# A decoder layer on eight cores: queue orders, PSUM banks, a barrier and the opening loads rearranged in one change

### Which function is being tuned?

```
m = max(max(s), sink);  p = exp(s - m)
w = p / (sum(p) + exp(sink - m))
```

### What does the change do?

It has seven parts. None changes what is computed.

1. `pt` uses bank 5 for the first half and bank 0 for the second, with a semaphore each; `e_tr` moves from bank 0 to bank 6.
2. Orders within a mixer slot. TensorE: `wo(p-1,1)` goes behind `pool_mm(p)`. ScalarE: the copy of PT[1] goes between the exponentials of the first half's two banks; `g_sq(p-1,1)` behind those of the second half; `sink_exp` to the slot's end. VectorE: PT[0] and mixT are copied between the two first scores; the pooled differences go ahead of attention (one of them behind `f_mean`); the mean of the output and z go behind mix_in, z behind `a_evac` and `a_mean`. GpSimd: `f_pow` first, then the sink difference, `g_pow`, `a_pow`, the store, the denominators' sum, and then the trailing sums.
3. The negated maximum is two `tensor_scalar` of one column; the sink difference and the denominators' sum move from VectorE to GpSimd.
4. The opening: the seven constants go to ScalarE's DMA queue; w_in and the x blocks alternate on SP's; the mask loads earlier; TensorE transposes blocks 0 to 4 ahead of block 0's matmuls, and VectorE's order follows.
5. The barrier has four drains, without GpSimd's; GpSimd still waits for it.
6. FFN, ScalarE: the taps of gate and value are separate; the gelu of j - 1 stands between them.
7. FFN, tail and norm in halves: sums of squares in steps 1 and 2, mean in 3, power and the two scalings in 4 and 5, store in 6; the next window's square in 16, mean in 17, power in 18, scaling in 18 and 19.

```diff
-    nc.gpsimd.drain().then_inc(s.bar, 1)
-    nc.scalar.wait_ge(s.bar, 5 * n)
+    nc.scalar.wait_ge(s.bar, 4 * n)
...
+PTBS = (PTB, TRB)
...
-        wait_bank(claim(PTB, s.pt_sb, 2 * p + half + 1))
+        wait_bank(claim(PTBS[half], s.pt0_sb if half == 0 else s.pt1_sb, p + 1))
...
-        wait_bank(claim(TRB, s.mixT, p + 1))
+        wait_bank(claim(PVB, s.mixT, p + 1))
...
-        if p > 0:
-            wo(p - 1, 1)
         if p + 1 < NSLOT:
             qk(p + 1, 1)
         pool_mm(p)
+        if p > 0:
+            wo(p - 1, 1)
...
+    act.dma_start(out=t.b_kvu[:], in_=d.b_in[:, 512:1280].partition_broadcast(128)).then_inc(s.d_const, 16)
...
-            exps(p + 1, 0, (0, 1))
+            exps(p + 1, 0, (0,))
         pt_evac(p)
+        if p + 1 < NSLOT:
+            exps(p + 1, 0, (1,))
...
-        dve.scalar_tensor_tensor(out=t.nm[p % 2][:, h:h + 2], in0=t.mx[p % 2][:, h:h + 2], scalar=-1.0, in1=t.nsink[:, h:h + 2],
-                                 op0=ALU.mult, op1=ALU.min).then_inc(s.scores, 1)
+        dve.tensor_scalar(out=t.nm[p % 2][:, h:h + 1], in0=t.mx[p % 2][:, h:h + 1], scalar1=-1.0, scalar2=t.nsink[:, h:h + 1],
+                          op0=ALU.mult, op1=ALU.min)
+        dve.tensor_scalar(out=t.nm[p % 2][:, h + 1:h + 2], in0=t.mx[p % 2][:, h + 1:h + 2], scalar1=-1.0, scalar2=t.nsink[:, h + 1:h + 2],
+                          op0=ALU.mult, op1=ALU.min).then_inc(s.scores, 1)
...
-        attn(p)
-        sample(p)
         if sn is not None and bi == 2:
             diff(sn, 0)
         if sn is not None and bi == 3:
             diff(sn, 1)
-            diff(sn, 2)
-        if p > 0:
-            g_mean(p - 1)
+        attn(p)
+        sample(p)
         if p + 1 < NSLOT:
             score(p + 1, 1, 0)
             score(p + 1, 1, 1)
-            sink_diff(p + 1)
         f_mean(p)
-        if p > 0:
-            z_out(p - 1)
+        if sn is not None and bi == 3:
+            diff(sn, 2)
         mix_in_attn(p)
         part(1)
+        if p > 0:
+            g_mean(p - 1)
         if norm_of_slot(p) is not None:
             a_evac(norm_of_slot(p))
         if norm_after_slot(p) is not None:
             a_mean(norm_after_slot(p))
+        if p > 0:
+            z_out(p - 1)
...
+    def den_sum(p):
+
+        pool.wait_ge(s.probs, 8 * p + 8)
+        pool.wait_ge(s.es, p + 1)
+        pool.tensor_tensor(out=t.den[p % 2][:], in0=t.den[p % 2][:], in1=t.es[p % 2][:], op=ALU.add).then_inc(s.den, 1)
...
+        f_pow(p)
+        if p + 1 < NSLOT:
+            sink_diff(p + 1)
         if p > 0:
             g_pow(p - 1)
-        f_pow(p)
+        if norm_after_slot(p) is not None:
+            a_pow(norm_after_slot(p))
         if p > 0:
             store(p - 1)
-        if norm_after_slot(p) is not None:
-            a_pow(norm_after_slot(p))
+        if p + 1 < NSLOT:
+            den_sum(p + 1)
...
             if j < NJ:
-                first_tap(w, j)
+                first_tap(w, j, 0)
             if j > 0:
                 gelu(w, j - 1)
-            if j == 1 and w > 0:
-                tail_sq(4 * w - 1)
+            if j < NJ:
+                first_tap(w, j, 1)
+            if j in (1, 2) and w > 0:
+                tail_sq(4 * w - 1, j - 1)
...
-            if j == 1 and w > 0:
-                tail(4 * w - 1)
-            if j == 18 and w < LAST:
-                norm_scale(4 * w + 4)
+            if j == 3 and w > 0:
+                tail_mean(4 * w - 1)
+            if j in (4, 5) and w > 0:
+                tail_scale(4 * w - 1, j - 4)
+            if j == 17 and w < LAST:
+                norm_mean(4 * w + 4)
+            if j in (18, 19) and w < LAST:
+                norm_scale(4 * w + 4, 512 * (j - 18), 512 * (j - 17))
```

More of the change, by code:

```diff
@@ L680, in mix_pe @@
     pe.wait_ge(s.ident_ready, 1)
-    a_tr(0)
-    a_tr(1)
+    for a in range(5):
+        a_tr(a)
     pe.wait_ge(s.win, 16)
@@ L808, in pt_evac @@
             act.wait_ge(s.pv, p)
-        act.copy(out=t.PT[1][:], in_=bank_bf(t, PTB)).then_inc(s.pt_sb, 1)
+        act.copy(out=t.PT[1][:], in_=bank_bf(t, TRB)).then_inc(s.pt1_sb, 1)
     def f_sq_attn(p):
@@ L1207, in mix_dve @@
             score(p + 1, 0, 0)
-            score(p + 1, 0, 1)
         pt_evac(p)
@@ L1211, in mix_dve @@
             mixT(p - 1)
+        if p + 1 < NSLOT:
+            score(p + 1, 0, 1)
         if norm_of_slot(p) is not None:
@@ L1342, in mix_pool @@
     pool.wait_ge(s.mhalf, 1)
-    for a in range(2):
-        a_pow(a)
-    pool.dma_start(out=t.B[:], in_=d.c_bias.rearrange("p (h k) -> p h k", h=8)).then_inc(s.d_bias, 16)
-    for a in range(2, 5):
+    for a in range(5):
         a_pow(a)
@@ L1356, in mix_pool @@
     a_pow(7)
+    sink_diff(0)
+    den_sum(0)
     a_pow(8)
@@ L1659, in gelu, with tail_sq @@
         act.activation(out=c, in_=c, func=AF.Gelu_apprx_tanh).then_inc(s.gelu, 1)
-    def tail_sq(n):
+    def tail_sq(n, half):
         M = tail_rows(n)
-        if n >= 2:
+        if half == 0 and n >= 2:
             act.wait_ge(s.d_y[n % 2], 16 * (n // 2))
-        else:
+        elif half == 0:
             act.wait_ge(s.d_z[n % 2], z_dmas(NSLOT - 1 - (NSLOT - 1 - n) % 2))
-        for half in range(2):
-            act.wait_ge(s.dn_mm, 2 * n + half + 1)
-            act.activation(out=t.ytmp[n % 2][0:M, half * 512:(half + 1) * 512], in_=bank(t, tail_banks(n)[half])[0:M, :],
-                           func=AF.Square, accum_out=t.ssq2[4 + n % 4][0:M, half:half + 1]).then_inc(s.t_sq, 1)
+        act.wait_ge(s.dn_mm, 2 * n + half + 1)
+        act.activation(out=t.ytmp[n % 2][0:M, half * 512:(half + 1) * 512], in_=bank(t, tail_banks(n)[half])[0:M, :],
+                       func=AF.Square, accum_out=t.ssq2[4 + n % 4][0:M, half:half + 1]).then_inc(s.t_sq, 1)
     for w in range(NWIN):
@@ L1696, in ffn_act @@
             if i < 3:
-                tail_sq(4 * w + i)
-    tail_sq(MINI - 1)
-    tail_sq(MINI)
+                for half in range(2):
+                    tail_sq(4 * w + i, half)
+    for n in (MINI - 1, MINI):
+        for half in range(2):
+            tail_sq(n, half)
 def mini_bank(t, m, hv):
@@ L1743, in tail, with tail_scale @@
         mean_sq(dve, t, s, st, t.stat[4 + n % 4][0:M, 0:1], q[0:M, 2:3], D, s.t_ms)
+    def tail_scale(n, half):
+        M = tail_rows(n)
         dve.wait_ge(s.t_rstd, n + 1)
-        for half in range(2):
-            dve.scalar_tensor_tensor(out=y[0:M, half * 512:(half + 1) * 512], in0=bank(t, tail_banks(n)[half])[0:M, :],
-                                     scalar=t.stat[4 + n % 4][0:M, 2:3], in1=t.g_post_ffn_bc[0:M, half * 512:(half + 1) * 512],
-                                     op0=ALU.mult, op1=ALU.mult).then_inc(s.t_y, 1)
+        dve.scalar_tensor_tensor(out=t.ytmp[n % 2][0:M, half * 512:(half + 1) * 512], in0=bank(t, tail_banks(n)[half])[0:M, :],
+                                 scalar=t.stat[4 + n % 4][0:M, 2:3], in1=t.g_post_ffn_bc[0:M, half * 512:(half + 1) * 512],
+                                 op0=ALU.mult, op1=ALU.mult).then_inc(s.t_y, 1)
+    def tail(n):
+        tail_mean(n)
+        tail_scale(n, 0)
+        tail_scale(n, 1)
     def mini_conv(m, hv):
```

157 lines of the change are left out of this document (74 added, 83 removed).

### What did one profiled run look like?

The page is one execution under the profiler, slowest core; times in us unless marked ns, Lnnn a source line. Parts: engine busy times, 40 slices in busy tenths (PEclk is TensorE's granted clock), DMA queues, the critical chain, the costliest instruction groups (busy, mean ns, idle before and its releaser), DMA issues.

```text
span 1605.5 us, 27723 instructions; the slowest of 8 cores (1585.0 to 1605.5 us)
## 1 busy us (share of the span) xinstructions
PE 1431.0 (89%) x8546; PEld 706.3 (44%) x8546; DVE 1006.2 (63%) x1861; ACT 788.4 (49%) x1795; POOL 513.0 (32%) x553
## 2 busy tenths in 40 slices
PE   3468988788889766999999999999999999999998
PEld 2234545444444432444444444444444444444453
DVE  3367676677777743764764754755755765755771
ACT  1347666677677542543543543543543543543531
POOL 1144333254444422332332332332332332332321
PEclk9779999899899877999999999999999999999999
DMA  7598342466763456953023022022022022024004
GB/s 224 163 218 211 70 103 48 138 132 119 151 107 61 62 88 122 183 100 67 1 46 61 1 53 53 1 52 54 1 53 53 1 53 53 1 44 57 1 2 66
DMA packets 46496, 123.39 MB, mean 77 GB/s; under 512 B 13601, under 2 KB 23039, under 8 KB 46032
## 3 DMA queue, kind: packets, MB, share of 16 engines
q0 software_dynamic: 21584, 53.84, 22.6%
q1 hardware_dynamic: 24548, 67.68, 14.3%
q10 hardware_dynamic: 220, 0.09, 0.0%
HBM read 104.99 MB, written 54.24 MB: 99 GB/s over the span
## 4 chain that ended last, share of the span: by engine, by line
PE 42%; DVE 18%; issue 15%; ACT 13%; POOL 7%; DMA 2%; SPq 1%; POOLq 1%; DVEq 1%; ACTq 0%
PE ps L1584 19%; PE ps L1568 8%; DVE cc L1732 7%; ACT cc L1652 6%; POOL a_sb L1844 6%; PE ps L612 4%; DVE mx L982 4%; PE ps L513 3%; ACT cc L1659 2%; PE ps L562 2%; DVE z L1051 1%; ACT z L837 1%; DMA g_post_mix_bc<-g_post_mix 1%; ACT xb L768 1%; DVE xT L959 1%
## 5 line engine op out<-in xcount | busy, mean ns | idle before, releaser
L1732 DVE SCALAR_TENSOR_TENSOR cc<-ps,cwb,cc 128x510 f32<-128x510 f32 x704 | 480.4, 744 | 193.9 <-ACT cc L1652 193.8
L1568 PE MATMUL ps<-xT,W_up 128*128 128x512 bf16 x2176 | 483.6, 380 | 27.5 <-DVE cc L1732 26.4
L1652 ACT ACTIVATE cc<-ps,cwb 128x510 f32<-128x510 f32 x352 | 256.6, 773 | 365.4 <-POOL a_sb L1844 244.6
L1844 POOL TENSOR_TENSOR a_sb<-cc,cc 128x510 bf16<-128x510 f32 x176 | 225.7, 1283 | 444.8 <-ACT cc L1659 416.5
L1568 PEld LDWEIGHTS ps<-xT,W_up 128*128 128x128 bf16 x2176 | 206.9, 98 | 301.8 <-issue 68.9
L1584 PE MATMUL ps<-W_dn,a_sb 128*128 128x512 bf16 (+1 forms) x1408 | 308.6, 379 | 0.0
L1584 PEld LDWEIGHTS ps<-W_dn,a_sb 128*128 128x128 bf16 (+1 forms) x1408 | 149.6, 107 | 146.5 <-issue 1.5
L1262 POOL TENSOR_TENSOR stat<-stat,mhalf 128x1 f32<-128x1 f32 (+1 forms) x103 | 69.7, 677 | 340.7 <-DVE stat L411 340.2
L798 ACT ACTIVATE P<-ps,nm 128x256 bf16<-128x256 f32 (+2 forms) x264 | 119.6, 463 | 97.8 <-DVE nm L984 67.7
L513 PE MATMUL ps<-xT,W_in 128*128 128x512 bf16 x576 | 152.5, 414 | 0.9 <-DVE xT L959 0.9
L1568 PE MATMUL ps<-xT,W_in 128*128 128x512 bf16 x640 | 141.8, 379 | 1.0 <-DVE cc L1732 1.0
(11 more groups left out here) (204 smaller groups left out, 1458.9 us busy)
## 6 DMA issues: line engine op xcount, KB each, us to landing
y_prompt<-z POOLq DMA_DIRECT2D x56, 512.0 KB, 5.8
x<-xp SPq DMA_DIRECT2D x32, 512.0 KB, 5.9
x_in<-y_prompt SPq DMA_DIRECT2D x28, 512.0 KB, 3.9
W_up<-w_up POOLq DMA_DIRECT2D x16, 384.0 KB, 7.3
W_dn<-w_down POOLq DMA_DIRECT2D x2, 2816.0 KB, 60.7
W_up<-w_in SPq DMA_DIRECT2D x8, 640.0 KB, 6.6
W_up<-w_o SPq DMA_DIRECT2D x8, 512.0 KB, 5.4
y_prompt<-z POOLq DMA_DIRECT2D x8, 504.0 KB, 5.5
```

The lines of the kernel that those rows point to most:

```text
L1568: ins = pe.matmul(out=bank(t, bk), lhsT=up_weights(t, hv, j, c), rhs=t.x1nT[:, c, :], start=(c == 0), stop=(c == 7))
L1652: act.activation(out=t.cc[k % 2][hv][:, 0:WOUT], in_=bank(t, GV[k % 2][hv])[:, 2:512], func=AF.Identity, bias=t.cwb[:, ch, 3:4], scale=t.c ...
L1732: dve.scalar_tensor_tensor(out=c, in0=bank(t, GV[k % 2][hv])[:, i:i + WOUT], scalar=t.cwb[:, hv * NJ + j, i:i + 1], in1=c, op0=ALU.mult, o ...
L1844: pool.tensor_tensor(out=t.a_sb[:, j, 0:WOUT], in0=c[0][:, 0:WOUT], in1=c[1][:, 0:WOUT], op=ALU.mult).then_inc(s.a_mul, 1)
```

### What were the times without the change?

| | |
|---|---|
| time, median of 3 runs | 1607.95 us (1605.8 to 1608.91) |
| the profiled execution | 1606.55 us, its span 1605.5 us (core 2, the slowest) |
| spans of the 8 cores | 1585.0 to 1605.5 us |
| mean granted clock of TensorE, by core | 0.955 to 0.970 |
| busy on core 2: PE, DVE, ACT, POOL | 1431.0, 1006.2, 788.4, 513.0 us |
| chain that ended last: PE, DVE, issue, ACT, POOL | 42, 18, 15, 13, 7% |

### Did it help?

Run time went down by 3.0%.

The change made the kernel faster: the ratio to the kernel before is 0.970, with an interval of 0.967 to 0.973, and 0.966 (0.960 to 0.973) when it was timed again; that is some 50 us off 1607, where 74.9 were forecast and 1533 us. Its executions lie at 1554 to 1561 us; all times here leave out the executions in which the cores of a die ran at a lower clock. The profiled one took 1556.17 us, and its slowest core is core 3.

What follows compares the result with a forecast made beforehand. TensorE's density was taken to bound the FFN, paced by a 3.53 us loop, and waits the mixer. Terms 24.5 + 14.4 + 25 + 5 + 6 = 74.9 us gave 1533 us; own range 1517 to 1550, 8 in 10 range 1502 to 1567.

Steps and rivals of the forecast that it cites:

- three marks of failure: W_dn landing after the first up-projection, the third slot over 16 us, or FFN windows staying near 119.6 us.
- FFN order: Seven full FFN windows: second tap behind the gelu, tail and norm halved; 3.5 us less each, 24.5 in all.
- the loop: FFN up step: ScalarE's taps and gelu, then GpSimd's product; 3.53 us falling to 2.8, under TensorE's 3.46.
- GpSimd's drain: Hand-over from mixer to FFN: without this drain TensorE's stall goes and the first window ends 14.4 us sooner.
- with 8 us to spare: Hand-over: W_dn, issued near 619 and taking 60.7 us, lands near 680, before the up-projection's end at 688.6.
- Mixer slots: Mixer: shorter waits give 3.5 us a block, 25 us over 29 slots; the last four slots 5 more.
- the new wait: Third slot of a superblock: attention waits about 3 us behind the pooled difference and GpSimd's adds; fourth slot about 1.4.
- 4.4 come back: Mixer block: of 7.5 us of waits removed, 4.4 return as waits for attention, leaving 3.1.
- Opening: Start of kernel: constants on ScalarE's queue land sooner, first projections from about 54 instead of 59.03; 6 us taken.
- The lock: Mixer, second rival: VectorE and GpSimd's shared port also holds tensor_scalar; 10 us less gain, 1543 us; chance 0.05.
- first and fourth rivals: First: mixer gives nothing, 1564 us, chance 0.24. Fourth: FFN stays at 3.53 us a step, 1558, chance 0.06.
- The slower case: Mixer: late adds delay the next z and adds, 6.7 us lost in each of 14 slots; 1652 us, chance 0.04.

Runs made afterwards that it cites:

- the run before it: The changed kernel with SyncE's copies behind the first window's loads and the first and second pooled differences behind attention: 1529.8 to 1531.9 us.

### Why was the prediction right, and where it was not?

The sign and the two largest mechanisms held; the sum was 25 us too high, in three terms: 13 in the mixer, 9 at the hand-over, 6 in the opening, less 3 that the FFN gave beyond its term. The time lies outside the forecast's own range, 1517 to 1550, and two of the three marks of failure were met: W_dn landed after the first up-projection, and third slots lasted over 16 us.

*FFN order: right.* 27 us against 24.5; the loop fell under TensorE's 3.46, VectorE fits, and the cover sufficed. The 0.4 us set aside for the window's start was not needed: 75.97 and nothing more.

*GpSimd's drain: right in what it removes, wrong in what is late next.* The tap came as forecast. The step that failed is "with 8 us to spare": W_dn landed 7 to 10 us late, and 14.4 us became 5. The rest of the term was sound: with W_dn in time the stage fell by 15.3. Two readings failed in that step. The 60.7 of the earlier trace rows is core 2's, the median of two issues, of which the later one decides; and core 2 had the fastest of the eight. The others had 61.4 to 67.5, and six of the eight waited for W_dn already, 0.9 to 3.6 us. Core 0 of the kernel before, the same two views:

```profile
698.06 1.01 PE L1554 MATMUL ps<-ident_b,xb 128*128 128x128 bf16 x8 [3.16 <-DMA W_dn<-w_down]
```

```profile
W_dn<-w_down POOLq DMA_DIRECT2D x2, 2816.0 KB, 67.5
```

And the sentence that SyncE's loads share the engines "as before" left their price out, which is 15 us of landing.

*Mixer slots: the new wait right, the size not.* 17 us came instead of 30, too little in each of the three rows. The waits of the earlier trace rows did go, 7.0 us a block on core 3, and the third slot's wait is 2.9 us where 3 were forecast. Three steps missed. First, "4.4 come back" is 6.2 a block (18.5 of named waits in three): attention's 4.0 were in the sum, but the projections' wait for z's bank (1.2 a block) and the scores' for qT (0.8) were on no list. So the waits give 0.9 a block there instead of 3.1. Another 1.2 come from TensorE's busy time (155.0 to 151.3 in three blocks), where 0.4 were set down for the clock; how much of the 1.2 is the clock was not separated. Together the block gains 2.3 instead of 3.5. Four of the seven third slots (14.2 to 17.0 us) are over 16; the difference's place costs 2.7 us a block, as the run without it showed (10.7 us in slots 13 to 27). Second, 3.5 a block was spread over all 29 slots, though the first 13 are not like the block that was read: one of them waits for a store that is 28 us on its way, and two carry the sample rows' products and had no wait to lose (17.38 us with TensorE busy 16.97 in one of them before). On core 3 these two even took 20.6 and 19.6 us instead of 17.4 and 17.2, at a granted clock of 0.83 instead of 1.00. All the same the 13 gave 6.4 of 11.4, and the 15 like the block gave 5.3 of 13.1, so the block's own sum missed as well; the 13 alone differ by 5 us between executions (212.6, 216.6 and 217.7 in three kernels with the mixer as before). Third, the gain was put down to the bank and the scores. The runs give the bank 2 us at most, and show that without W_o's place (and its square's), which the prediction names in half a sentence, nothing of the gain is left. What W_o's place or the scores' new form would give alone was not run.

*Opening: a wrong base.* The new times were right (54.48 for about 54, the projections' end 63.3 for 62.3). The old one was that of core 2, at 59.03 the second latest of eight, and its wait of 12.94 us the longest; the others waited 3.0 to 12.6. Against the median the projections start 1.5 us later, and the first slot 0.5 sooner.

*Rivals.* The lock did not hold the one-column tensor_scalar: 0.215 us at most in 132, some of them beside GpSimd's adds. It does hold a wide one: VectorE's scaling of 1024 columns took 1.37 us beside an add (330.38) and 0.747 at the median of 33. By the Trainium skill (SBUF — State Buffer, "Who interferes with whom") tensor_scalar can take the shared port and wait, where its operands meet conditions; the trace agrees for the wide form, and the one-column form was never held. The time came nearest to the first and fourth rivals' 1564 and 1558, by neither's way: the mixer gave over half, not nothing, and the FFN all. The slower case did not start: the adds are 2.3 to 2.4 us late in the third slot of every block, and no later from one to the next.

### What carries over to other kernels?

A stage's gain ends at the next thing that is late, so its landing time has to be read on every core: the slowest core was out of line in both DMA terms, each time to the forecast's favour. The named waits that a change removes are not yet its gain: of 7.0 us a block, 6.2 came back, a third of them under names that were on no list. Stages before and after have to be cut at the same instruction, and slots with a store, a load or other products in them are counted apart. When an engine's queue must wait for another engine, put there the work that is already in hand (W_o here), and put whatever may be late behind what others wait for, not ahead of it.

### What did the runs show of the hardware?

Copies from memory to memory, for which no engine waits in this stage, cost 12 us: 2.9 MB of them, issued 9 us behind the down weights, made these land at 67.6 instead of 52.3 us. In the same way 1 MB of cache and 2 MB of x in flight made a 0.5 MB store take 28.1 us (25.9 in the run before it), which takes 5.8 without them. And the drain of GpSimd's queue is the whole of the 8.6 to 10.9 us at the stage's end: without it, and with the other four drains kept, ScalarE follows VectorE by 0.2 us. Why that drain takes so long no run shows.
